# Expert weights laid out as one contiguous row block per partition in a one-core decoder layer

## Chip, cores and metric

The kernel runs on one core of one Trainium2 chip. The metric is the device time of one execution in microseconds (us): the median of 3 runs was 569.26 us, with 567.73 and 569.27 as the lowest and the highest.

## What is computed

One layer of a hybrid trunk on 256 tokens of width 1024, all float32. First comes a mixer with three branches (a gated MLP, a differential attention, a stick-breaking attention), merged and added to the input. Then comes the part that the change touches, a mixture of 16 experts:

```python
xn = rms_norm(h, norm_ffn_gain)
h1 = silu(einsum('td,edf->tef', xn, w1)) * einsum('td,edf->tef', xn, w3)
y  = einsum('tef,efd->td', h1 * gate[:, :, None], w2)
x  = rms_norm(h + y, final_gain)
```

D is 1024 and the experts' inner width F is 512. Each token uses two of the 16 experts; a router that works in groups of four chooses them and gives the gates. Each expert has w1 and w3 of 1024 x 512 and w2 of 512 x 1024, so 2 MB each.

## The kernel before

**The mixer** takes the first half of the time and is left as it is, apart from what it hands over: the residual rows h_sb (2 tiles of 128 tokens x 1024). Its weights come through the first 4 of the 8 slots of a ring of 2 MB slots in SBUF; the experts use all 8.

**Normalization and routing.** DVE writes the normalized rows xn = h_sb * rs * gain, two instructions of 128x1024 at line 968. Behind them on the same queue stands the whole router arithmetic (lines 1000 to 1121), some 60 small dependent instructions that wait first for ACT's exponentials at line 693. TensorE waits for their results: for the chosen experts at L1416, then for the selection matrix `sel` (L1068) at the first gathers, then for the plan (L1121). The plan is a table of passes: a pass works on one pair of experts and up to 64 tokens of each. With these inputs there are 9 passes for the 8 pairs. The kernel puts the number and the pair of each pass in registers, and every engine loops over the passes.

**A pass on TensorE** (`expert_pass`, lines 1452 to 1505) is in this order:

- the product with w1 of both experts (`two_experts`, L1440, 8 contraction tiles of 128 rows, 32 matmuls in the profile for the 16 calls, since each float32 call shows as two),
- two transposes of `sel` and the gate sums (L1467, L1469),
- the product with w3 (again L1440),
- half of the next pass's gather of columns 0 to 511 (L1427, 8 entries), a matmul of xn with the 0/1 matrix `sel`,
- four transposes of `he` (L1484), for which it waits on DVE's `he` at L1134,
- the other half of that gather,
- the two products with w2, for output columns 0 to 511 (b = 0) and 512 to 1023 (b = 1), in 4 contraction tiles each (L1440),
- the scatter of the results onto the token rows (L1503), with the gather of columns 512 to 1023 in between.

DVE's `he` at L1134 is the product of w3's result in PSUM (bank 7), the gate and silu: one instruction of 128x512, issued after the wait for w3's last matmul.

**Layout.** A contraction tile k of w1 is the rows k*128 to k*128+127, one in each partition: `"(k p) n -> p k n"`. In SBUF partition p so holds 8 pieces of 512 floats (2 KB), which lie 256 KB apart in HBM. xn's columns k*128 to k*128+127 are that tile's features. w2's 512 rows make 4 tiles in the same way.

**SP issues the loads.** A whole w1 matrix is one transfer (`expert_chunk`, L370). w3 comes in two by contraction tiles (`w3_chunk`, L377), w2 in two by output columns (`w2_chunk`, L384): the left half of the columns, then the right. After the first pairs, SP waits in `next_w3_w2` for the last w3 product of a pair, issues the four w3 halves of the next pair, waits for y_done of b = 0, issues the two left halves of w2, waits for y_done of b = 1 and issues the two right halves. `next_w1` comes before or behind it. TensorE waits for the left halves (`w2_left`) before b = 0 and for the right ones (`slot_full`) before b = 1.

Of the kernel before, what the change touches and what calls it, by code (L numbers as in the profile page):

```python
# [22 lines left out]
ALU = mybir.AluOpType  # L23
# [3 lines left out]
P = 128  # L27
# [5 lines left out]
def trunk(nc, x, norm_mix_gain, w_in, gmlp_w_s, gmlp_b_s, gmlp_v_gain, diff_lambda, diff_subln_gain,  # L33
          w_up_a, w_up_b, w_up_c, w_out, norm_ffn_gain, router_w, router_bias,
          moe_w1, moe_w3, moe_w2, final_gain, out):
    T, D = x.shape[1], x.shape[2]
    TT, KD = T // P, D // P
# [8 lines left out]
    KF = F // P  # L46
# [83 lines left out]
    with ExitStack() as ctx:  # L130
# [3 lines left out]
        def sem(name):  # L134
            return ctx.enter_context(nc.semaphore(name))
# [89 lines left out]
        PJ, UP, SC, TR, OV = 0, 2, 4, 6, 7  # L225

        slot_full = [sem(f"slot_full{s}") for s in range(RING)]
        w2_left = [sem(f"w2_left{e}") for e in range(2)]
        w3_top = [sem(f"w3_top{e}") for e in range(2)]
        ld_x = [sem(f"ld_x{a}") for a in range(TT)]  # L230
        ld_gain, ld_small, ld_ws, ld_ffn, ld_final, first_half = (
# [91 lines left out]
        def col(c, n=1):  # L323
            return st[:, c:c + n]
# [36 lines left out]
        @block.sync  # L361
        def _(sp):
            for a in range(TT):
                sp.dma_start(h_sb[:, a, :], x[0, a * P:(a + 1) * P, :]).then_inc(ld_x[a], 16)
            sp.dma_start(gain[:, :], norm_mix_gain[0].partition_broadcast(P)).then_inc(ld_gain, 16)
            for event in events:
                sp.sem_inc(event, 1)
            def expert_chunk(j, matrix, idx):

                sp.dma_start(ring[:, j, :].rearrange("p (k n) -> p k n", n=matrix.shape[3]),  # L370
                             matrix[0, idx].rearrange("(k p) n -> p k n", p=P)).then_inc(slot_full[j], 16)

            def w3_chunk(e, idx, b):

                ks = slice(b * KD // 2, (b + 1) * KD // 2)
                dst = ring[:, W3_SLOTS[e], :].rearrange("p (k n) -> p k n", n=F)[:, ks, :]
                sp.dma_start(dst, moe_w3[0, idx].rearrange("(k p) n -> p k n", p=P)[:, ks, :])\  # L377
                    .then_inc(slot_full[W3_SLOTS[e]] if b else w3_top[e], 16)

            def w2_chunk(e, idx, b):  # L380

                cols = slice(b * 512, (b + 1) * 512)
                dst = ring[:, W2_SLOTS[e], :].rearrange("p (k n) -> p k n", n=D)[:, :, cols]
                sp.dma_start(dst, moe_w2[0, idx].rearrange("(k p) n -> p k n", p=P)[:, :, cols])\  # L384
                    .then_inc(slot_full[W2_SLOTS[e]] if b else w2_left[e], 16)

            for i in range(NC):
                if i >= MIX_RING:
                    sp.wait_ge(*unit_read(last_unit[i - MIX_RING]))
                dst = ring[:, i % MIX_RING, :].rearrange("p (k n) -> p k n", k=chunks[i].shape[1])  # L390
                if i == 0:
                    sp.dma_start(dst[:, :, 0:HALF], chunks[i][:, :, 0:HALF]).then_inc(first_half, 16)
                    sp.dma_start(dst[:, :, HALF:CW], chunks[i][:, :, HALF:CW]).then_inc(slot_full[0], 16)
                else:
                    sp.dma_start(dst, chunks[i]).then_inc(slot_full[i % MIX_RING], 16)

            def mixer_left(j):

                if j < MIX_RING:
                    last = last_unit[max(i for i in range(NC) if i % MIX_RING == j)]  # L400
                elif j < MIX_RING + 2:
                    last = max(q for q in range(NU) if q % HI_RING // 2 == j - MIX_RING)
                else:
                    last = set_unit(SETS - 1, 1) if j == MIX_RING + 2 else set_unit(3, 2)
                sp.wait_ge(*unit_read(last))

            for e in range(2):
                mixer_left(W1_SLOTS[0][e])
                expert_chunk(W1_SLOTS[0][e], moe_w1, e)
            for e in range(2):  # L410
                mixer_left(W3_SLOTS[e])
                for b in range(2):
                    w3_chunk(e, e, b)
            for e in range(2):
                mixer_left(W2_SLOTS[e])
                for b in range(2):
                    w2_chunk(e, e, b)
            for e in range(2):
                mixer_left(W1_SLOTS[1][e])
                expert_chunk(W1_SLOTS[1][e], moe_w1, 2 + e)  # L420

            def next_w1(p, odd, passes):
                sp.wait_ge(w1_done, passes + 1)
                for e in range(2):
                    expert_chunk(W1_SLOTS[odd][e], moe_w1, 2 * p + 4 + e)

            def next_w3_w2(p, passes):
                sp.wait_ge(w3_done, passes + 1)  # L430
                for b in range(2):
                    for e in range(2):
                        w3_chunk(e, 2 * p + 2 + e, b)
                for b in range(2):
                    sp.wait_ge(y_done, 2 * passes + b)
                    for e in range(2):
                        w2_chunk(e, 2 * p + 2 + e, b)

            sp.wait_ge(planned, 1)
            with sp.Fori(0, PAIRS // 2 - 1) as pp:  # L440
                for odd in range(2):
                    p = pp * 2 + odd
                    passes = planned_value(sp, UP_TO, p, 1, PASSES)
                    w1_first = planned_value(sp, W1_FIRST, p, 0, 3)
                    with sp.If(w1_first > 0):
                        next_w1(p, odd, passes)
                        next_w3_w2(p, passes)
                    with sp.Else():
                        next_w3_w2(p, passes)
                        next_w1(p, odd, passes)  # L450
            with sp.Fori(PAIRS - 2, PAIRS - 1) as p:
                passes = planned_value(sp, UP_TO, p, 1, PASSES)
                next_w3_w2(p, passes)
            for a in range(TT):
                sp.wait_ge(rows_ready, a + 1)
                sp.dma_start(out[0, a * P:(a + 1) * P, :], xn[:, a, :]).then_inc(stored, 16)
            sp.wait_ge(stored, 16 * TT)
# [275 lines left out]
        def _(dve):  # L733
# [231 lines left out]
            dve.tensor_scalar(col(NRS, TT), col(RS, TT), -1.0, None, ALU.mult).then_inc(nrs_ready, 1)  # L965
            dve.wait_ge(ld_ffn, 16)
            for a in range(TT):
                dve.scalar_tensor_tensor(out=xn[:, a, :], in0=h_sb[:, a, :], scalar=col(RS + a),
                                         in1=gain[:, :], op0=ALU.mult, op1=ALU.mult).then_inc(xn2_ready, 1)


            n_step = [0]
# [151 lines left out]
            def expert_pass(n):  # L1124
                pair = planned_value(dve, PAIR, n + 1, 0, PAIRS - 1)
                nth = planned_value(dve, NTH, n + 1, 0, T // J)
                dve.wait_ge(gt_turned, n + 2)
                dve.wait_ge(gated_ready, n + 2)
                select(pair, nth)
                gate_rows(pair, n + 1)  # L1130
                dve.wait_ge(silu_ready, n + 2)
                dve.wait_ge(gt_ready, n + 2)
                dve.wait_ge(w3_done, n + 2)
                dve.scalar_tensor_tensor(out=he, in0=bank[:, 7, :], scalar=gate_col[:, :], in1=silu,  # L1134
                                         op0=ALU.mult, op1=ALU.mult).then_inc(he_ready, 1)
                for b in range(2):
                    dve.wait_ge(ye_a, 2 * n + 2 + b)
                    cols = slice(b * 512, (b + 1) * 512)
                    dve.tensor_tensor(ye_lo[:, cols], bank[:, 7 - b, :], ye_hi[:, cols].bitcast(F32),  # L1139
                                      ALU.subtract).then_inc(ye_d, 1)  # L1140
                gathered_rows(n + 1)
# [16 lines left out]
        def _(pe):  # L1158
# [274 lines left out]
            def two_experts(dst, lhsT, rhs, tiles, second_half=()):  # L1433

                for k in range(tiles):
                    if k == 4:
                        for wait in second_half:
                            pe.wait_ge(*wait)
                    for e in range(2):
                        last = pe.matmul(bank[e * J:(e + 1) * J, dst, :], lhsT[:, k, e * J:(e + 1) * J],  # L1440
                                         rhs[e][:, k, :], start=(k == 0), stop=(k == tiles - 1))
                return last
# [9 lines left out]
            def expert_pass(n):  # L1452
# [33 lines left out]
                gather(0, (2, 3))  # L1486

                pe.wait_ge(heT_ready, n + 2)
                for left in w2_left:
                    pe.wait_ge(left, pair * 16 + 16)  # L1490
                w2 = matrices(W2_SLOTS, KF)
                for b in range(2):
                    if b:
                        landed(W2_SLOTS, pair * 16 + 16)
                    two_experts(7 - b, heT, [w[:, :, b * 512:(b + 1) * 512] for w in w2], KF).then_inc(y_done, 1)

                for b in range(2):
                    for ready, y in ((ye_a, ye_hi), (ye_d, ye_lo)):
# [35 lines left out]
```

## Time and profile before

| what | value |
|---|---|
| median of 3 runs | 569.26 us |
| the profiled execution, its own time | 570.32 us |
| its span (first to last instruction) | 568.6 us |
| mean granted TensorE clock | 0.969 |
| busy: TensorE / weight loads | 531.2 us (93%) / 349.7 us (61%) |
| busy: DVE / ACT / POOL | 208.5 us (37%) / 172.5 us (30%) / 12.6 us (2%) |
| moved by DMA | 145.19 MB, mean 255 GB/s |

The profile is of one execution. "Busy" is the time in which at least one instruction of the engine runs; of TensorE the ends are modelled. The two numbers of a partly filled stretch, busy time and the rate of the DMA, are means over the stretch; the expert stage begins at about 303.7 us and its last matmul ends at about 560.1 us.

### The profile page before, as it was taken

The numbers are of one execution on the slowest core, as the hardware profiler recorded it, in microseconds if no ns is written. First come the engines' busy times: TensorE is split into PE (matmuls) and PEld (weight loads), VectorE is DVE, ScalarE is ACT, GpSimd is POOL, SyncE is SP. The second block draws the span as 40 slices with busy tenths as digits, with TensorE's granted clock in tenths as the row PEclk, the third lists the DMA queues.
The fourth block names the chain that finished last, engine by engine and source line by source line (L and its number), as shares of the span: only waits on it lengthen the run. The fifth ranks groups of instructions, "written<-read, shape, count | busy, mean of one in ns | idle before, by whom it ended". The sixth has DMA issues, their size and how long they took to land.

```text
span 568.6 us, 7202 instructions
## 1 busy us (share of the span) xinstructions
PE 531.2 (93%) x2804; PEld 349.7 (61%) x2805; DVE 208.5 (37%) x314; ACT 172.5 (30%) x259; POOL 12.6 (2%) x29
## 2 busy tenths in 40 slices
PE   2899999789899999999988999999999999999994
PEld 2898998677678888887854444444444544454442
DVE  3667676647334485465281111111111111111113
ACT  4454557735722253542220101010101011111113
POOL 7000000000000000000000000000000000000000
PEclk9999999979959999999978999999999999999998
DMA  8984445232320571969880998999929979999971
GB/s 258 369 312 158 166 170 187 97 114 63 120 114 1 179 266 61 386 227 369 311 310 0 329 387 299 390 387 387 387 93 344 387 288 391 387 387 386 387 290 74
DMA packets 71092, 145.19 MB, mean 255 GB/s; under 512 B 1888, under 2 KB 3952, under 8 KB 71072
## 3 DMA queue, kind: packets, MB, share of 16 engines
q1 hardware_dynamic: 70416, 143.14, 69.4%
q0 software_dynamic: 656, 1.78, 1.0%
q8 instruction: 13, 0.21, 0.2%
q14 instruction: 7, 0.06, 0.0%
HBM read 143.87 MB, written 1.05 MB: 255 GB/s over the span
## 4 chain that ended last, share of the span: by engine, by line
PE 87%; DVE 5%; ACT 4%; DMA 2%; issue 2%; SPq 0%; DVEq 0%; ACTq 0%
PE bank L1440 34%; PE bank L1199 25%; PE bank L1186 10%; PE bank L1427 7%; PE bank L1503 3%; DMA ring<-in_w_in 2%; DVE ring_lo L750 1%; PE bank L1323 1%; PE bank L1322 1%; PE bank L1484 1%; PE bank L1297 1%; PE bank L1402 1%; PE bank L1467 1%; ACT diff L605 1%; PE bank L1469 1%
## 5 line engine op out<-in xcount | busy, mean ns | idle before, releaser
L1440 PE MATMUL bank<-ring,work 128*64 128x512 f32 x864 | 193.1, 600 | 3.6 <-issue 3.3
L1440 PEld LDWEIGHTS bank<-ring,work 128*64 128x64 f32 x864 | 62.2, 138 | 115.5 <-issue 114.3
L750 DVE TENSOR_TENSOR ring_lo<-ring,w_hi 128x2048 fp32r<-128x2048 f32 x38 | 86.1, 2286 | 26.6 <-ACT w_hi L548 26.6
L548 ACT ACTIVATE w_hi<-ring 128x2048 fp32r<-128x2048 f32 x37 | 70.3, 1909 | 72.9 <-PE bank L1199 42.3
L1427 PEld LDWEIGHTS bank<-work,xn 128*128 128x128 f32 x320 | 39.2, 194 | 9.2 <-issue 7.3
L1427 PE MATMUL bank<-work,xn 128*128 128x128 f32 x320 | 41.7, 280 | 0.0
L1139 DVE TENSOR_TENSOR ye_lo<-bank,ye_hi 128x512 fp32r<-128x512 f32 x18 | 12.4, 691 | 77.5 <-ACT ye_hi L715 77.5
L1199 PE MATMUL bank<-w_hi,x_hi 128*128 128x512 f32 x144 | 39.3, 395 | 0.4 <-DVE work L785 0.4
L1199 PE MATMUL bank<-w_hi,x_lo 128*128 128x512 f32 x144 | 38.5, 390 | 0.0
L1199 PE MATMUL bank<-ring_lo,x_hi 128*128 128x512 f32 x144 | 38.5, 390 | 0.0
L705 ACT ACTIVATE work<-bank 128x512 f32<-128x512 f32 x9 | 5.4, 597 | 96.8 <-PE bank L1440 96.8
L1068 DVE TENSOR_TENSOR work<-iota,work 128x256 f32 (+1 forms) x10 | 4.3, 425 | 75.1 <-PE bank L1469 75.0
L1199 PEld LDWEIGHTS bank<-w_hi,x_hi 128*128 128x128 f32 x144 | 26.5, 188 | 6.8 <-issue 1.4
L1199 PEld LDWEIGHTS bank<-w_hi,x_lo 128*128 128x128 f32 x144 | 27.0, 188 | 5.7
L1199 PEld LDWEIGHTS bank<-ring_lo,x_hi 128*128 128x128 f32 x144 | 27.0, 188 | 5.7
L710 ACT ACTIVATE work<-bank 128x512 f32<-128x512 f32 x9 | 5.4, 597 | 73.6 <-PE bank L1484 73.6
L715 ACT ACTIVATE ye_hi<-bank 128x512 fp32r<-128x512 f32 x18 | 10.8, 597 | 52.5 <-PE bank L1440 52.5
L1134 DVE SCALAR_TENSOR_TENSOR work<-bank,gate_col,work 128x512 f32<-128x512 f32 x9 | 6.8, 751 | 53.1 <-PE bank L1440 53.1
L1186 PE MATMUL bank<-x_hi,w_hi 128*128 128x256 f32 x160 | 23.0, 301 | 2.8 <-DVE w_hi L766 2.8
L1186 PEld LDWEIGHTS bank<-x_hi,w_hi 128*128 128x128 f32 x160 | 21.3, 205 | 4.1 <-issue 3.9
L1186 PE MATMUL bank<-x_lo,w_hi 128*128 128x256 f32 x160 | 21.5, 289 | 0.0
L1186 PE MATMUL bank<-x_hi,ring_lo 128*128 128x256 f32 x160 | 20.8, 283 | 0.0
(239 smaller groups left out, 530.3 us busy)
## 6 DMA issues: line engine op xcount, KB each, us to landing
ring<-in_moe_w SPq DMA_DIRECT2D x64, 1024.0 KB, 13.9
ring<-in_moe_w SPq DMA_DIRECT2D x16, 2048.0 KB, 15.9
ring<-in_w_in SPq DMA_DIRECT2D x13, 2048.0 KB, 8.2
ring<-in_w_out SPq DMA_DIRECT2D x2, 2048.0 KB, 10.9
ring<-in_w_in SPq DMA_DIRECT2D x2, 1024.0 KB, 13.4
ring<-in_w_up_b SPq DMA_DIRECT2D x1, 2048.0 KB, 7.4
ring<-in_w_up_c SPq DMA_DIRECT2D x1, 2048.0 KB, 7.5
ring<-in_w_up_a SPq DMA_DIRECT2D x1, 2048.0 KB, 7.8
```

The source lines that it names most:

```text
L548: act.activation(hi(q), raw(q), ACT.Copy).then_inc(w_hi_ready, 1)
L605: act.activation(w, w, ACT.Exp, scale=-1.0).then_inc(c_abs, 1)
L715: act.activation(ye_hi[:, b * 512:(b + 1) * 512], bank[:, 7 - b, :], ACT.Copy).then_inc(ye_a, 1)
L750: dve.tensor_tensor(lo(q), raw(q), hi(q).bitcast(F32), ALU.subtract).then_inc(w_lo_ready, 1)
L1134: dve.scalar_tensor_tensor(out=he, in0=bank[:, 7, :], scalar=gate_col[:, :], in1=silu, op0=ALU.mult, op1=ALU.mult).then_inc(he_ready, 1)
L1139: dve.tensor_tensor(ye_lo[:, cols], bank[:, 7 - b, :], ye_hi[:, cols].bitcast(F32), ALU.subtract).then_inc(ye_d, 1)
L1186: ins = pe.matmul(dst[:, i * T:(i + 1) * T], w[:, k, i * P:(i + 1) * P], xp[:, k, :], start=(part + i + k == 0), stop=(part == 2 and k == ...
L1199: ins = pe.matmul(bank[:, b + a, :], sp[:, k0 + k, rows], w[:, k, :], start=(first and part + k == 0), stop=(last and part == 2 and k == 3))
L1297: pe.matmul(b[:, 0:W3], from_here[:, :], w, start=True, stop=False, skip_group_check=True)
L1427: ins = pe.matmul(bank[:, 4 + b, k * P:(k + 1) * P], xn[:, a, (4 * b + k) * P:(4 * b + k + 1) * P], sel[:, a * 2 * J:(a + 1) * 2 * J], sta ...
L1440: last = pe.matmul(bank[e * J:(e + 1) * J, dst, :], lhsT[:, k, e * J:(e + 1) * J], rhs[e][:, k, :], start=(k == 0), stop=(k == tiles - 1))
L1503: pe.matmul(bank[:, 2 * b + a, :], selT[:, a * P:(a + 1) * P], y[:, b * 512:(b + 1) * 512], start=False, stop=False, skip_group_check=True)
```

## The change

The contraction rows are dealt out differently. Partition p now takes the rows 8p to 8p+7 of w1 and w3 (one run of 16 KB in HBM) and the rows 4p to 4p+3 of w2 (16 KB). Tile k is then the rows k, k+8, k+16, ... So that the other operand matches, DVE writes xn with feature 8q+k at column k*128+q, and `he` with inner feature 4q+f at column f*128+q. In order of the features, each written element now lands 128 floats (512 B) behind the last; the reads stay contiguous.

w2 comes in two halves by contraction tiles (0 and 1, then 2 and 3, both of full width) instead of by columns. As both y products read both halves, SP waits once for y_done of b = 1 and then issues all four, and TensorE waits for the first half before b = 0 and for the second before the third tile of b = 0.

```diff
-                             matrix[0, idx].rearrange("(k p) n -> p k n", p=P)).then_inc(slot_full[j], 16)
+                             matrix[0, idx].rearrange("(p k) n -> p k n", p=P)).then_inc(slot_full[j], 16)
...
-                sp.dma_start(dst, moe_w3[0, idx].rearrange("(k p) n -> p k n", p=P)[:, ks, :])\
+                sp.dma_start(dst, moe_w3[0, idx].rearrange("(p k) n -> p k n", p=P)[:, ks, :])\
...
-                cols = slice(b * 512, (b + 1) * 512)
-                dst = ring[:, W2_SLOTS[e], :].rearrange("p (k n) -> p k n", n=D)[:, :, cols]
-                sp.dma_start(dst, moe_w2[0, idx].rearrange("(k p) n -> p k n", p=P)[:, :, cols])\
-                    .then_inc(slot_full[W2_SLOTS[e]] if b else w2_left[e], 16)
+                ks = slice(b * KF // 2, (b + 1) * KF // 2)
+                dst = ring[:, W2_SLOTS[e], :].rearrange("p (k n) -> p k n", n=D)[:, ks, :]
+                sp.dma_start(dst, moe_w2[0, idx].rearrange("(p k) n -> p k n", p=P)[:, ks, :])\
+                    .then_inc(slot_full[W2_SLOTS[e]] if b else w2_top[e], 16)
...
+                sp.wait_ge(y_done, 2 * passes + 1)
                 for b in range(2):
-                    sp.wait_ge(y_done, 2 * passes + b)
                     for e in range(2):
                         w2_chunk(e, 2 * p + 2 + e, b)
...
-                dve.scalar_tensor_tensor(out=xn[:, a, :], in0=h_sb[:, a, :], scalar=col(RS + a),
-                                         in1=gain[:, :], op0=ALU.mult, op1=ALU.mult).then_inc(xn2_ready, 1)
+                by_k = "p (q k) -> p q k"
+                dve.scalar_tensor_tensor(out=xn[:, a, :].rearrange("p (k q) -> p q k", k=KD),
+                                         in0=h_sb[:, a, :].rearrange(by_k, k=KD), scalar=col(RS + a),
+                                         in1=gain[:, :].rearrange(by_k, k=KD), op0=ALU.mult, op1=ALU.mult)                   .then_inc(xn2_ready, 1)
...
-                dve.scalar_tensor_tensor(out=he, in0=bank[:, 7, :], scalar=gate_col[:, :], in1=silu,
-                                         op0=ALU.mult, op1=ALU.mult).then_inc(he_ready, 1)
+                by_f = "p (q f) -> p q f"
+                dve.scalar_tensor_tensor(out=he.rearrange("p (f q) -> p q f", f=KF),
+                                         in0=bank[:, 7, :].rearrange(by_f, f=KF), scalar=gate_col[:, :],
+                                         in1=silu.rearrange(by_f, f=KF), op0=ALU.mult, op1=ALU.mult)                   .then_inc(he_ready, 1)
...
-                    if k == 4:
+                    if k == tiles // 2:
...
-                for left in w2_left:
+                for left in w2_top:
                     pe.wait_ge(left, pair * 16 + 16)
                 w2 = matrices(W2_SLOTS, KF)
+                w2_rest = [(slot_full[j], pair * 16 + 16 + 16 * before_experts(j)) for j in W2_SLOTS]
                 for b in range(2):
-                    if b:
-                        landed(W2_SLOTS, pair * 16 + 16)
-                    two_experts(7 - b, heT, [w[:, :, b * 512:(b + 1) * 512] for w in w2], KF).then_inc(y_done, 1)
+                    two_experts(7 - b, heT, [w[:, :, b * 512:(b + 1) * 512] for w in w2], KF,
+                                () if b else w2_rest).then_inc(y_done, 1)
```

## Rows read from the trace of the kernel before

**Rows 1.** The page: busy times, then GB/s in 40 slices of the span.
```profile
PE 531.2 (93%) x2804; PEld 349.7 (61%) x2805; DVE 208.5 (37%) x314; ACT 172.5 (30%) x259; POOL 12.6 (2%) x29
...
GB/s 258 369 312 158 166 170 187 97 114 63 120 114 1 179 266 61 386 227 369 311 310 0 329 387 299 390 387 387 387 93 344 387 288 391 387 387 386 387 290 74
```

**Rows 2.** Chain that ended last, last pass: start us, us, what.
```profile
539.53 7.02 PE bank L1440 x32
546.55 1.09 PE bank L1427 x8
547.64 0.52 PE bank L1484 x4
548.16 0.89 PE bank L1427 x8
549.05 7.02 PE bank L1440 x32
```

**Rows 3.** Waits, 303.7 to 560 us: engine line, releaser, us in total, times, longest.
```profile
PE bank L1440 <- issue: 3.3, 4, 2.6
```

**Rows 4.** Windows: stretch us, length, busy us (x) of PE, PEld, DVE, ACT, POOL, PEclk, DMA share, GB/s.
```profile
97.00:101.00 4.00, 4.00 (x19) 3.31 (x18) 1.79 (x4) 3.87 (x7) 0.00 (x0) 1.00 1.01 413
...
478.00:550.00 72.00, 71.71 (x376) 33.08 (x374) 8.95 (x15) 9.10 (x19) 0.00 (x0) 1.00 1.05 387
...
418.00:426.00 8.00, 7.92 (x39) 2.77 (x37) 0.68 (x1) 0.30 (x1) 0.00 (x0) 1.00 0.00 0
```

**Rows 5.** Timeline from 348.3 us, around `he`: start us, us, engine, line, op.
```profile
348.36 0.97 PEld L1427 LDWEIGHTS bank<-work,xn 128*128 128x128 f32 x8 [0.81 <-issue]
...
348.59 0.75 DVE L1134 SCALAR_TENSOR_TENSOR work<-bank,gate_col,work 128x512 f32<-128x512 f32 x1 [5.92 <-PE bank L1440]
348.68 2.51 SPq L377 DMA_DIRECT2D ring<-in_moe_w  x4
349.39 0.42 PEld L1484 LDWEIGHTS bank<-ident,work 128*128 128x128 f32 x4
```

**Rows 6.** Timeline of DVE, 284.6 to 288.5 us.
```profile
284.76 2.47 DVE L968 SCALAR_TENSOR_TENSOR xn<-h_sb,st,gain 128x1024 f32<-128x1024 f32 x2
...
287.30 0.12 DVE L996 TENSOR_SCALAR tab<-iota 128x16 f32<-128x16 f32 x1
287.58 0.18 DVE L996 TENSOR_SCALAR work<-work 128x32 f32<-128x32 f32 x1 [0.16 <-ACT work L693]
```

**Rows 7.** DVE groups by form, 280 to 304 us: busy us, mean ns; idle before.
```profile
L968 DVE SCALAR_TENSOR_TENSOR xn<-h_sb,st,gain 128x1024 f32<-128x1024 f32 x2 | 2.5, 1278 | 0.0
...
L1053 DVE SCALAR_TENSOR_TENSOR work<-work 128x16 f32<-128x16 f32 x2 | 0.3, 175 | 0.1
...
L993 DVE TENSOR_TENSOR work<-tab,iota 128x24 f32<-128x24 f32 x1 | 0.2, 177 | 0.0
```

**Rows 8.** The page: the group of `he` (L1134), mean ns behind its busy us.
```profile
L1134 DVE SCALAR_TENSOR_TENSOR work<-bank,gate_col,work 128x512 f32<-128x512 f32 x9 | 6.8, 751 | 53.1 <-PE bank L1440 53.1
```

**Rows 9.** Line L384, the w2 loads, 526 to 552 us: ns min/median/max, first and last start.
```profile
L384 SPq DMA_DIRECT2D ring<-in_moe_w x4: 2502/2546/2585, 529.6 to 537.4; - x4
...
DMA to landing us min/median/max: 14.1/14.3/14.4
```

**Rows 10.** Chain that ended last, from 297 us; the first product of passes 1 to 3.
```profile
297.07 4.01 PE bank L1427 x32
301.08 2.62 issue
303.70 8.78 PE bank L1440 x32
...
333.62 7.09 PE bank L1440 x32
...
362.01 7.09 PE bank L1440 x32
```

**Rows 11.** Windows, the first pass's slow stretch, columns as in rows 4.
```profile
304.50:308.00 3.50, 3.50 (x12) 1.20 (x10) 0.00 (x0) 0.00 (x0) 0.00 (x0) 0.53 0.00 0
```

More of the change, by code:

```diff
@@ L227, in trunk @@
         slot_full = [sem(f"slot_full{s}") for s in range(RING)]
-        w2_left = [sem(f"w2_left{e}") for e in range(2)]
+        w2_top = [sem(f"w2_top{e}") for e in range(2)]
         w3_top = [sem(f"w3_top{e}") for e in range(2)]
```

## The prediction

> **What bounds the kernel now.** I read the page first. TensorE is busy 93% of the span; but in the second half the DMA engines move a steady 387 GB/s too [rows 1]. So the question is which of the two the expert stage waits for. The chain that ended last answers it: through the passes it stays on TensorE with no transfer in it, one group starting where the last ended [rows 2] (there are nine passes of the same pattern). The waits agree: from the first pass to the end, TensorE's own idle time at its costliest line, L1440, is 3.3 us in four places, 2.6 of them ahead of the first product, and a transfer released none of it [rows 3]. Last, do the transfers slow the matmuls? In 72 us at a full 387 GB/s TensorE is busy 71.71, and in 8 us without any transfer 7.92 [rows 4]; a w2 or w3 product takes 7.02 us either way. So the weights are loaded in time, by a small margin, and TensorE sets the pace. What the change can alter is what TensorE waits for: DVE's `he` in each pass, DVE's xn ahead of the router, and the landing of w2.
>
> **The loads.** The same bytes come in the same number of transfers; only the runs in HBM grow. This trace has loads with longer rows, the mixer's w_up with 4 KB rows, at 413 GB/s where the 2 KB rows of the experts get 387 [rows 4]. I expect 387 to 413 GB/s, and a gain of zero from it: what hides it is TensorE's pass of 362.01 - 333.62 = 28.4 us [rows 10], which waits for no transfer now. Only if TensorE did wait would it be worth something.
>
> **SP's wait and TensorE's earlier need for w2.** SP drops one wait and the first two w2 transfers go out behind y_done of b = 1 instead of b = 0, half of a 7.02 us product later, so 3.5 us. On SP only w2 and, in most pairs, the next w1 stand behind that wait. Do the DMA engines run dry? In the pass shown SP starts on w3 at 348.68 [rows 5]; four transfers of 1 MB at 387 GB/s last 10.8 us, to 359.5 at the earliest, and y_done of b = 1 comes 9.5 us behind the end of w3's product at 348.4 (2.5 us of gather and transposes and 7.02 [rows 2]), at 357.9. So the queue still holds work. At the other end, the last w2 transfer is issued at 537.4 and lands 14.3 us later, at 551.7 [rows 9]. Today its data is first read halfway through the 7.02 us, at 549.05 + 3.51 = 552.56: a lead of 0.9 us. With the change it is read after two of b = 0's four tiles, at 549.05 + 1.76 = 550.81: 0.9 us too late if all else stood still. It doesn't: TensorE comes later by all that is added below (about 4 us by then), and 413 GB/s over the 72 us would bring the landing forward by 4.5 us. I cost it at zero, with 0.9 as its upper end if neither holds; below zero is excluded, since nothing waits there now.
>
> **`he`, nine times.** DVE starts at 348.59 and ends at 349.34; the weight loads of the gather that stands between end at 348.36 + 0.97 = 349.33, and those of the transposes of `he` start at 349.39 [rows 5]. So `he` is exactly as long as its cover: any nanosecond more is on TensorE's path, in each of 9 passes. Work behind it moves along and regains nothing.
>
> **xn, two instructions.** They end at 287.23; the three short ones that follow end at 287.42, and the next one waited 0.16 us for ACT before it started at 287.58 [rows 6]. So of what the two grow by, 0.16 us is hidden and the rest goes into the router's chain and through it into TensorE, which waits for the chosen experts, then for the selection matrix and the plan [rows 10]. POOL, which also waits for xn, only loads the final gain, needed at the end.
>
> **The price of a scattered write.** No instruction of this size in the trace writes elements that lie apart. An element costs (1278 - 751) / 512 = 1.03 ns in contiguous order [rows 7, 8]. Lower bound: no extra. The nearest rows are on this side, though weak: L1053 writes pairs with gaps in between, 16 elements in 175 ns, and L993 reads single floats 256 B apart, 24 elements in 177 ns [rows 7], both as short as contiguous ones; but 16 or 24 elements would show a price badly, and none of them writes singly. Upper bound: each element takes a second slot, so `he` costs what twice the elements cost: +0.53 us, and an xn +1.05. The sum is then 9 x 0.53 + 2 x 1.05 - 0.16 = 6.7 us; at the lower bound it is 0. I take two thirds of a slot, 0.69 ns: every element of both instructions is alone in its place, which none of the cheap rows has, so I go nearer to the upper end. That is 9 x 0.35 = 3.2 for `he` and 2 x 0.70 - 0.16 = 1.2 for xn, together 4.4 us.
>
> The Trainium skill, "Vector Engine (DVE) Microarchitecture Reference", section "Measured stream behaviour on trn2", speaks against this change: a DVE stream keeps its rate only in runs of at least two adjacent words, and a write that hops 4 KiB at each element cost 1.71 instead of 1.05 ns per column. By an estimate from that page the sum would be 9 x 0.34 + 2 x 0.67 - 0.16 = 4.2 us. The same table has 2.50 ns for a write that steps 24 words; by that the sum would be 9.5 us and the time 578.8. No row of this trace shows either.
>
> **Against the clock of the measurement.** The profiled execution took 570.32 us, 1.06 above the median of 569.26 (its span is 568.6). The terms are differences within it, so I add them to the median: 569.26 + 4.4 = 573.7 us. 0.3%, about what a measurement of this kernel can tell from no change, is 1.7 us; it is passed when the extra price exceeds a quarter of a slot (9 h + 4 h - 0.16 = 1.7 with h = 0.14 us for `he`).
>
> **Rivals.**
>
> - *A full slot or more* (0.25): `he` +0.53 or above, 576.0 us. For it: 512 B is a regular stride that may hit the same part of memory again and again; against it, nothing in the trace.
> - *Scattered writes are free, TensorE sets the pace as before* (0.14): 569.3. For it are the short rows of L1053 and L993. To it belongs the case that the transfers are still cut into 2 KB pieces: the same time.
> - *Faster, by the clock of the first pass* (0.07): the first w1 product takes 8.78 us against 7.09 in the second pass [rows 10], since from 304.5 to 308 the granted clock is at 0.53, in large part the level of 1.2 instead of 2.4 GHz [rows 11]. It follows TensorE's pauses during routing and ahead of the plan. If DVE's price is near zero and the changed timing spares this stretch, 1.7 us go: 567.6. It decides only while the extra price is under a quarter of a slot; against it, nothing in the change shortens the pauses.
> - *The transfers become the bound* (0.07): if row blocks load 5% more slowly than 387 GB/s, the 72 us of full load stretch by 3.6, and with the 0.9 by which w2 would be late 4.5 us come out: 573.8 even with writes for free. Against it are the 413 GB/s with longer rows [rows 4].
>
> **Numbers.** My forecast of 573.7 (571.0 to 575.5 by itself, a third to one slot) has 0.47. Slower by over 0.3% is that plus 0.25 and 0.07: 0.79; within 0.3%: 0.14; faster: 0.07. The range goes from 568.9, to take in the free case, to 577.7: a full slot (576.0) and one more stretch at the low clock (1.7).
>
> **What would show it.** L1134 at about 1.10 us instead of 0.75, L968 at about 1.98 instead of 1.28, L1427's first half followed by an idle TensorE ahead of L1484 of about 0.35 us, nine times; the first pass starting 1.2 us later. The rate of the DMA rises towards 413 GB/s with gaps between the bursts, and no wait of L1440 is released by a transfer. I am wrong if L1134 stays under 0.9 us, if TensorE waits for w2 at L1440, or if a pass without `he`'s delay isn't 28.4 us long.

## The result and the profile after

The changed kernel takes 573.44 us, the median of 4 runs (572.56 to 574.37), against 568.50 us for the kernel before in its now 4 runs. The ratio is 1.0084, with a 95% interval from 1.0061 to 1.0107: slower by 4.8 us, with 3.5 to 6.1 as the interval's ends. Forecast were 573.7 us and 4.4 us more.

The page of the changed kernel has the busy times (the line that answers to the first of [rows 1]), GB/s in 40 slices, the DMA packets, the shares of the chain by line, and the group of `he`, which is now line 1137 (its mean ns stands behind its busy us):

```profile
PE 532.7 (93%) x2804; PEld 351.3 (61%) x2805; DVE 213.0 (37%) x314; ACT 172.4 (30%) x259; POOL 12.6 (2%) x29
...
GB/s 258 372 302 152 169 169 191 96 109 71 122 101 1 195 247 83 391 246 351 317 263 15 397 425 229 410 423 419 321 14 403 424 220 397 429 422 428 421 68 74
DMA packets 32181, 145.19 MB, mean 254 GB/s; under 512 B 1889, under 2 KB 3953, under 8 KB 21921
...
PE bank L1444 33%; PE bank L1203 24%; PE bank L1190 10%; PE bank L1431 5%; PE bank L1507 3%; DMA ring<-in_w_in 2%; DVE work L1137 2%; DVE ring_lo L750 1%; PE bank L1488 1%; PE bank L1327 1%; PE bank L1326 1%; PE bank L1301 1%; PE bank L1471 1%; ACT diff L605 1%; PE bank L1473 1%
...
L1137 DVE SCALAR_TENSOR_TENSOR work<-bank,gate_col,work 128x512 f32<-128x512 f32 x9 | 10.0, 1108 | 53.1 <-PE bank L1444 53.1
```

Two things are seen at once. The loads did what the change says: over half of the packets are gone (71092 before), and the twelve full slices of the second half show 397 to 429 GB/s, seven of them above 420, where mostly 387 stood before. And `he` grew from 751 to 1108 ns and now stands in the chain that sets the end.

The timeline around it, in the pass that [rows 5] show of before:

```profile
349.57 0.97 PEld L1431 LDWEIGHTS bank<-work,xn 128*128 128x128 f32 x8 [0.81 <-issue]
...
349.80 1.10 DVE L1137 SCALAR_TENSOR_TENSOR work<-bank,gate_col,work 128x512 f32<-128x512 f32 x1 [5.91 <-PE bank L1444]
...
350.95 0.42 PEld L1488 LDWEIGHTS bank<-ident,work 128*128 128x128 f32 x4 [0.41 <-DVE work L1137]
```

The weight loads end at 350.54, DVE at 350.90: the transposes start at 350.95 and not at once. The chain that ended last shows what a pass costs now (the first two products stand for passes 1 and 2; the last line is the start of pass 3):

```profile
306.25 7.09 PE bank L1444 x32
...
334.83 7.09 PE bank L1444 x32
...
363.56 7.09 PE bank L1444 x32
```

From 334.83 to 363.56 are 28.73 us, where it was 28.39 [rows 10]: 0.34 more. The mean of passes 2 to 8, from the same chains, is 28.65 us against 28.30. The router's side, on DVE, against [rows 6]:

```profile
285.58 3.82 DVE L969 SCALAR_TENSOR_TENSOR xn<-h_sb,st,gain 128x1024 f32<-128x1024 f32 x2
...
289.44 0.13 DVE L998 TENSOR_SCALAR tab<-iota 128x16 f32<-128x16 f32 x1
289.60 0.18 DVE L998 TENSOR_SCALAR work<-work 128x32 f32<-128x32 f32 x1
```

xn takes 3.82 us for the two, 2.47 before, and the next step waits for DVE itself (289.57 to 289.60) and no longer 0.16 us for ACT. From the first xn to that step are 4.02 us instead of 2.82: 1.20 more. Last, the issues of w2's last four halves and the time to their landing, against [rows 9]:

```profile
L384 SPq DMA_DIRECT2D ring<-in_moe_w x4: 328/421/433, 531.5 to 532.9; - x4
...
DMA to landing us min/median/max: 9.2/12.3/15.2
```

SP issues each in 0.4 us where it took 2.5, and the last lands no later than 532.9 + 15.2 = 548.1 us. The last w2 product starts at 553.09, and the second half is first read 1.76 us into it, at 554.85. The lead of 0.9 us became one of at least 6.7.

### The profile page after: what moved, and what is told of

Same layout as the page of the kernel before. It is cut to its first block, busy times and chain, and to the rows that moved or that the text cites. A ratio compares the mean times of both kernels' runs of the same rounds, so it can differ in the third digit from the quotient of the medians.

```text
span 572.6 us, 7183 instructions
## 1 busy us (share of the span) xinstructions
PE 532.7 (93%) x2804; PEld 351.3 (61%) x2805; DVE 213.0 (37%) x314; ACT 172.4 (30%) x259; POOL 12.6 (2%) x29
## 4 chain that ended last, share of the span: by engine, by line
PE 84%; DVE 7%; ACT 4%; DMA 2%; issue 2%; DVEq 0%; SPq 0%; ACTq 0%
PE bank L1444 33%; PE bank L1203 24%; PE bank L1190 10%; PE bank L1431 5%; PE bank L1507 3%; DMA ring<-in_w_in 2%; DVE work L1137 2%; DVE ring_lo L750 1%; PE bank L1488 1%; PE bank L1327 1%; PE bank L1326 1%; PE bank L1301 1%; PE bank L1471 1%; ACT diff L605 1%; PE bank L1473 1%
## 5 line engine op out<-in xcount | busy, mean ns | idle before, releaser
L1137 DVE SCALAR_TENSOR_TENSOR work<-bank,gate_col,work 128x512 f32<-128x512 f32 x9 | 10.0, 1108 | 53.1 <-PE bank L1444 53.1
L1190 PEld LDWEIGHTS bank<-x_lo,w_hi 128*128 128x128 f32 x160 | 21.0, 202 | 0.0
```

Source lines behind the costliest of these rows:

```text
L1137: dve.scalar_tensor_tensor(out=he.rearrange("p (f q) -> p q f", f=KF), in0=bank[:, 7, :].rearrange(by_f, f=KF), scalar=gate_col[:, :], in1 ...
L1190: ins = pe.matmul(dst[:, i * T:(i + 1) * T], w[:, k, i * P:(i + 1) * P], xp[:, k, :], start=(part + i + k == 0), stop=(part == 2 and k == ...
```

## The experiments

Each was timed in 5 rounds beside the kernel before, which gave 568.6 to 569.0 us, except the probe, which ran once.

**One part at a time.** e1 and e2 split loads from writes, e3 and e4 split the two writes. In all four the order of the features and that of the weight rows don't match somewhere, so they sum other products; the instructions are the same in number and size.

e1 is the changed kernel with this edit; e3 has only the edit of xn, and e4 only that of `he`:

```diff
-                dve.scalar_tensor_tensor(out=xn[:, a, :].rearrange("p (k q) -> p q k", k=KD),
-                                         in0=h_sb[:, a, :].rearrange(by_k, k=KD), scalar=col(RS + a),
-                                         in1=gain[:, :].rearrange(by_k, k=KD), op0=ALU.mult, op1=ALU.mult)                   .then_inc(xn2_ready, 1)
+                dve.scalar_tensor_tensor(out=xn[:, a, :], in0=h_sb[:, a, :], scalar=col(RS + a),
+                                         in1=gain[:, :], op0=ALU.mult, op1=ALU.mult).then_inc(xn2_ready, 1)
...
-                dve.scalar_tensor_tensor(out=he.rearrange("p (f q) -> p q f", f=KF),
-                                         in0=bank[:, 7, :].rearrange(by_f, f=KF), scalar=gate_col[:, :],
-                                         in1=silu.rearrange(by_f, f=KF), op0=ALU.mult, op1=ALU.mult)                   .then_inc(he_ready, 1)
+                dve.scalar_tensor_tensor(out=he, in0=bank[:, 7, :], scalar=gate_col[:, :], in1=silu,
+                                         op0=ALU.mult, op1=ALU.mult).then_inc(he_ready, 1)
```

e2 is the kernel before with both parts of it the other way round.

> The row-block loads, the w2 halves by contraction tile and the moved waits stay; DVE writes both tensors contiguously as before, so features and weight rows don't match and the outputs are of another sum. If the scattered writes are the whole cost: ratio 1.000 (568.5 us, within 0.3%), the DMA still at about 420 GB/s, L1137's successor at 0.75 us, no idle TensorE ahead of the transposes of he. If the loads or the later w2 requests cost something as well (rival): 1 to 2 us slower, with a wait at a w2 product or slower matmuls.

> The loads, w2 halves and waits of before; DVE's scattered writes of the change (again another sum). If the writes are the whole cost: 9 x 0.36 + 2 x 0.71 - 0.16 = 4.5 us, 573.0 us, ratio 1.008, like the changed kernel. If the new loads carry part of the cost: under 572. If the new loads saved something that the writes hid: above 574.

> The change with xn written contiguously. Nine delays of TensorE by 0.36 us less the few hundredths of cover: 3.2 us, so 571.7 us, ratio 1.0056. The rival that he's delay is absorbed elsewhere and that the cost sits ahead of the passes: under 570.

> The change with he written contiguously. 2 x 0.71 - 0.16 = 1.3 us through the router's chain: 569.8 us, ratio 1.002. The clock rival: the later chain moves the stretches at the low clock; if they leave the first w1 product (7.09 instead of 8.78 us), and nothing else slows, 568.1; if they catch more work than before, up to 571.5.

| run | median us | ratio | 95% interval |
|---|---|---|---|
| e1 loads only | 570.02 | 1.0016 | 0.9998 to 1.0034 |
| e2 writes only | 574.09 | 1.0101 | 1.0084 to 1.0117 |
| e3 loads and `he` | 573.08 | 1.0082 | 1.0056 to 1.0108 |
| e4 loads and xn | 570.36 | 1.0028 | 1.0012 to 1.0044 |

The writes alone give the whole loss and the loads alone none that stands clear of zero; a cost of up to 1.9 us isn't excluded by e1's times. e2's 5.7 us (4.8 to 6.6) lie a little above the 4.5 expected, and its 574.09 us just past the 574 that was to mean that the new loads save something. e1's trace gives neither a cost nor a saving a place. TensorE is as busy as before while the transfers run, and never waits for one (a window of e1; the columns are those of [rows 4]):

```profile
478.00:550.00 72.00, 71.69 (x376) 33.15 (x374) 8.95 (x15) 8.61 (x19) 0.00 (x0) 1.00 0.93 392
```

Before it was 71.71 of 72 [rows 4]. e3's 4.7 us (3.2 to 6.1) hold the 3.2 expected at their lower end; e4's 1.6 us (0.7 to 2.5) hold 1.3.

The chains of the traces are sharper than the times, since the part ahead of the experts differs from execution to execution: the first xn starts between 282.89 and 285.72 us, and within that span also under kernels with the same loads. The last step of the chain (DVEq is DVE's sequencer), here of before and of the changed kernel:

```profile
564.20 1.19 DVEq L130
```

```profile
568.23 1.19 DVEq L130
```

Measured from the start of the first product to the start of that step, in us:

| trace | `he` written | first product | to the last step |
|---|---|---|---|
| before | contiguous | 8.78 | 260.50 |
| e1 loads only | contiguous | 8.78 | 260.49 |
| e4 loads and xn | contiguous | 7.09 | 258.84 |
| e3 loads and `he` | scattered | 8.78 | 263.63 |
| changed kernel | scattered | 7.09 | 261.98 |
| e2 writes only | scattered | 7.09 | 261.90 |

Between rows with the same first product, `he` costs 3.1 us, and the loads 0.01 less and 0.08 more. So the new loads neither cost nor save time in the expert stage, and what e2 and e3 show beyond the expected has no place there.

**The clock rival** is real in the traces, but it doesn't decide. The chain of e4 and of e1, from the end of the router to the first product:

```profile
298.70 4.91 PE bank L1429 x32
...
305.34 7.09 PE bank L1442 x32
```

```profile
297.87 4.18 PE bank L1427 x32
...
304.51 8.78 PE bank L1440 x32
```

With xn scattered, the last stretch at the low clock lies over the first gathers (4.91 instead of 4.18 us) and not over the first product, which takes 7.09 instead of 8.78. The windows show it, of before and then of the changed kernel (the clock is the third number from the end; 0.50 is the level of 1.2 GHz, 1.00 that of 2.4):

```profile
298.00:302.00 4.00, 3.08 (x28) 2.89 (x26) 2.86 (x14) 0.60 (x1) 0.00 (x0) 1.00 0.00 0
306.00:310.00 4.00, 4.00 (x16) 1.58 (x14) 0.00 (x0) 0.00 (x0) 0.00 (x0) 0.74 0.00 0
```

```profile
298.00:302.00 4.00, 4.00 (x15) 2.87 (x15) 3.55 (x19) 0.00 (x0) 0.00 (x0) 0.50 0.01 4
306.00:310.00 4.00, 3.75 (x18) 1.61 (x20) 0.00 (x0) 0.00 (x0) 0.00 (x0) 1.00 0.00 0
```

So the profiled execution of e4 has nearly the span of before (568.5 us), and that of the changed kernel is 572.6, only 4.0 above 568.6. In the profiled executions xn's scatter costs next to nothing: from the first xn to the last step of the chain are 279.44 us before, 279.28 in e1 and 279.51 in e4. The first product starts 1.7 us later, by xn and by the slower gathers, and gives back 1.69. In all seven traces in which DVE scatters xn (the changed kernel, e2, e4, e5, e8, e9, e11) the product is spared. With xn contiguous it isn't in before, e1 and e3, but is in e7 and e10 below; in e6, where POOL scatters xn, it isn't. Whether the later xn brings this about isn't shown. What the clock did in the runs without a profile isn't known; their medians show a loss for e4.

**What a scattered element costs.** The probe puts ten instructions of the form of `he` behind the passes, twice over; only the patterns differ.

```diff
+            both = xn[:, :, :].rearrange("p a (g e) -> p (a g) e", e=8)
+            f4, g4 = "p (q f) -> p q f", "p (q f) -> p f q"
...
+                probe(flat[:, 0:512], src, s1)
+                probe(flat[:, 0:512].rearrange("p (f q) -> p q f", f=4), src.rearrange(f4, f=4), s1.rearrange(f4, f=4))
+                probe(flat[:, 0:480].rearrange("p (f q) -> p q f", f=20), src[:, 0:480].rearrange(f4, f=20), s1[:, 0:480].rearrange(f4, f=20))
+                probe(xn[:, :, :].rearrange("p a (b n) -> p n (a b)", b=2)[:, 0:128, :], src.rearrange(f4, f=4), s1.rearrange(f4, f=4))
+                probe(both[:, :, 0:2], src.rearrange("p (g e) -> p g e", e=2), s1.rearrange("p (g e) -> p g e", e=2))
+                probe(both[:, :, 0:8:4], src.rearrange("p (g e) -> p g e", e=2), s1.rearrange("p (g e) -> p g e", e=2))
+                probe(flat[:, 0:1024:2], src, s1)
+                probe(flat[:, 0:512].rearrange("p (f q) -> p f q", f=4), src.rearrange(g4, f=4), s1.rearrange("p (f q) -> p f q", f=4))
+                probe(flat[:, 0:512].rearrange("p (f q) -> p f q", f=4), src.rearrange("p (f q) -> p f q", f=4), s1.rearrange(g4, f=4))
+                probe(flat[:, 0:512].rearrange("p (f q) -> p f q", f=4), src.rearrange(g4, f=4), s1.rearrange(g4, f=4))
```

In words: contiguous; single writes in steps of 128 (the form of `he`), of 24 and of 512 floats; pairs every 8 floats; single writes in steps of 4 and of 2; then contiguous writes with reads in steps of 4, from PSUM, from SBUF, from both.

> The changed kernel with 20 more DVE instructions ahead of the final norm, on the form of he (128x512, bank 7 and silu), each in another pattern and with a wait for the last; they overwrite xn tiles that nothing reads any more. Contiguous: 0.75 us. Scattered by 128 floats: 1.11. If the price is one per write that is alone in its place, single writes in steps of 2 floats cost as much, 1.1, those of 24 and 512 floats too, and pairs in steps of 8 floats cost 0.75. If it is a matter of the step's size (a rival), the columns differ. Reads in steps of 4 floats: 0.75 from PSUM if only writes pay; about 1.1 from SBUF if reads pay alike. Some 20 us longer in all.

The timeline of DVE in this run, one line for each, in the order of the diff:

```profile
561.44 0.75 DVE L1155 SCALAR_TENSOR_TENSOR xn<-bank,gate_col,work 128x512 f32<-128x512 f32 x1
562.22 1.10 DVE L1155 SCALAR_TENSOR_TENSOR xn<-bank,gate_col,work 128x512 f32<-128x512 f32 x1
563.36 1.34 DVE L1155 SCALAR_TENSOR_TENSOR xn<-bank,gate_col,work 128x480 f32<-128x480 f32 x1
564.73 1.09 DVE L1155 SCALAR_TENSOR_TENSOR xn<-bank,gate_col,work 128x512 f32<-128x512 f32 x1
565.86 0.75 DVE L1155 SCALAR_TENSOR_TENSOR xn<-bank,gate_col,work 128x512 f32<-128x512 f32 x1
566.64 1.12 DVE L1155 SCALAR_TENSOR_TENSOR xn<-bank,gate_col,work 128x512 f32<-128x512 f32 x1
567.80 0.75 DVE L1155 SCALAR_TENSOR_TENSOR xn<-bank,gate_col,work 128x512 f32<-128x512 f32 x1
568.59 0.75 DVE L1155 SCALAR_TENSOR_TENSOR xn<-bank,gate_col,work 128x512 f32<-128x512 f32 x1
569.37 1.11 DVE L1155 SCALAR_TENSOR_TENSOR xn<-bank,gate_col,work 128x512 f32<-128x512 f32 x1
570.52 1.11 DVE L1155 SCALAR_TENSOR_TENSOR xn<-bank,gate_col,work 128x512 f32<-128x512 f32 x1
```

My expectation was wrong in two points: single writes in steps of 2 are free, and a step of 24 floats costs more than the others. A step of 4, 128 or 512 floats costs 0.34 to 0.37 us for 512 elements, 0.7 ns each; pairs cost nothing. For steps of 24, 480 contiguous elements would take about 0.75 - 32 x 0.00103 = 0.72 us, so 0.62 us more, 1.3 ns each. Reads from SBUF in steps of 4 cost the same as writes, reads from PSUM nothing. This is the table of the Trainium skill's "Vector Engine (DVE) Microarchitecture Reference", section "Measured stream behaviour on trn2", in its main line (runs of two adjacent words are free, hops of single words cost about 0.65 cycles each): the runs agree, with 0.7 ns. Its costlier step of 24 words is there too. Its sentence that a port is at full rate only in runs of two or more adjacent words doesn't hold here: single writes in steps of 2 take 0.75 us.

**Giving `he` back its cover.** If TensorE idles only because `he` outlasts the gather in front of its transposes, more gather in front should hide it.

```diff
                 gather(0, (0, 1))
+                gather(1, (0, 1))
                 pe.wait_ge(he_ready, n + 2)
...
-                            gather(1, range(4))
+                            gather(1, (2, 3))
```

> The whole change, with TensorE's first half of the gather of columns 512 to 1023 taken from the scatter and put ahead of the transposes of he. Theory (TensorE idles only because he outlasts 0.97 us of weight loads): the cover is then twice as long, the idle time ahead of the transposes of he goes from 3.7 us to 0, a pass is 28.4 instead of 28.7 us, and the time falls by 9 x 0.34 = 3.1 us against the changed kernel, to about 570.4 (ratio 1.003 to before). Rival (he's length also delays ACT's copy of its transposes or DVE's later work): a new idle time ahead of the w2 product and no gain, 573.4.

It is slower than the change: 576.26 us, ratio 1.0131 (1.0105 to 1.0156). Neither theory had this. The chain of a pass of e5:

```profile
342.25 7.02 PE bank L1444 x32
349.27 1.98 PE bank L1431 x16
351.25 0.44 PE bank L1489 x4
351.69 0.89 PE bank L1431 x8
352.58 7.02 PE bank L1444 x32
359.60 1.60 PE bank L1508 x6
361.20 0.89 PE bank L1431 x8
362.09 0.46 PE bank L1508 x2
362.55 1.08 issue
```

The idle time ahead of the transposes is gone, as expected, and a new one of 1.08 us (0.92 to 1.09 over the passes) stands at the pass's end, released by nothing that the trace names. My reading is that the end of a pass had been the cover for TensorE's own sequencer: behind the wait for `ye_lo` of b = 1 it runs the loop's end, two register loads and a branch before it can issue the next product. In this pass `ye_lo` is done at 360.96 and the product starts at 363.62, 2.66 us later. e11 tests this with one more register load in the changed kernel.

```diff
                 odd = planned_value(pe, ODD, n, 0, 1)
+                planned_value(pe, NTH, n, 0, T // J)
```

> The changed kernel with one more register load from the plan at the head of TensorE's pass, whose value is not used. It tests why e5 lost: TensorE's sequencer passes the wait for ye_lo of b = 1 and then needs some 2.6 us for the loop's end, its two register loads and the branch before it can issue the next w1 product, which until now was just covered by the work queued behind that wait. If so, the extra load (0.5 to 1 us) is not hidden: the gap ahead of the w1 product grows from 0.2 to 0.7 us or more in each of 8 passes, 4 to 8 us longer (577.5 to 581.5). If the gap in e5 is the wait for a transfer or for the copies of the gathered rows: no more than 1 us longer, 574.4 or less.

580.97 us, ratio 1.0215 (1.0193 to 1.0238): 7.5 us more than the changed kernel, and the idle time reappears in the same place, 0.83 to 0.98 us a pass (chain of e11):

```profile
335.02 0.47 PE bank L1508 x2
335.49 0.83 issue
336.33 7.09 PE bank L1444 x32
```

The changed kernel's chain has at most 0.21 us there. So the head of the pass is bound by the sequencer with about nothing to spare; that e5's idle time is the same one is inferred from this, not measured by itself. Work may be moved on TensorE only where it leaves the tail of the pass as long as it is.

**Moving xn to POOL**, on top of e5:

```diff
+            for a in range(TT):
...
+                pool.tensor_scalar(xn_k, h_sb[:, a, :].rearrange(by_k, k=KD), col(RS + a), None,
+                                   ALU.mult).then_inc(xn_pool, 1)
+                pool.wait_ge(xn_pool, a + 1)
+                pool.tensor_tensor(xn_k, xn_k, gain[:, :].rearrange(by_k, k=KD), ALU.mult).then_inc(xn2_ready, 1)
```

> As e5, and xn's rows are scaled, multiplied and scattered on POOL, which idles there, while DVE goes straight to the router. The 1.3 us of xn are off the path if POOL is done before the first gathers at about 297 us (it has 11 us): 569.0 us or a little under, like the kernel before (ratio 1.000 to 1.002). If POOL is slower than that, the first gathers wait for it and the ratio is above 1.003.

581.20 us, ratio 1.0220 (1.0188 to 1.0252): worse than e5 by 4.9 us. POOL was done in time, but it held DVE up (timelines of POOL and of DVE in e6):

```profile
286.72 2.85 POOL L521 TENSOR_TENSOR xn<-xn,gain 128x1024 f32<-128x1024 f32 x1
...
287.10 2.52 DVE L999 TENSOR_TENSOR work<-work,rbias 128x32 f32<-128x32 f32 x1
```

A DVE instruction of 32 elements, 192 ns in the kernel before, takes 2.52 us and ends at 289.62, just behind POOL's at 289.57. There are two such, and some of 0.6 to 1.0 us, in the very chain that TensorE waits for. The clock has a part too: e6's first product takes 8.78 us and e5's 7.09, 1.7 of the 5.5 us between the two profiled executions.

**Letting TensorE read in steps.**

```diff
-                                        xn[:, a, (4 * b + k) * P:(4 * b + k + 1) * P],
+                                        xn[:, a, :].rearrange("p (q k) -> p k q", k=KD)[:, 4 * b + k, :],
...
-                    ins = pe.transpose(bank[:, 6, f * P:(f + 1) * P], he[:, f * P:(f + 1) * P], ident[:, :])
+                    ins = pe.transpose(bank[:, 6, f * P:(f + 1) * P], he.rearrange("p (q f) -> p f q", f=KF)[:, f, :], ident[:, :])
```

> The row-block loads, but both DVE writes contiguous; TensorE picks the order in its weight loads instead, which read xn in steps of 8 floats (gathers) and he in steps of 4 (transposes). The computation is the reference's. If a stepped weight load costs nothing: 568.5 to 569, ratio 1.000. If it costs per element as DVE's writes do (0.7 ns for each of 128 columns, 0.09 us a load): 36 loads of he and 320 of xn grow by 0.09 us each, where they aren't hidden by the matmuls, up to 30 us more.

602.37 us, ratio 1.0587 (1.0560 to 1.0614). A weight load of xn in steps of 8 floats takes 335 ns at the median instead of 192, one of `he` in steps of 4 takes 210 instead of 140 (one line each of the two sources in e7):

```profile
L1427 PEld LDWEIGHTS bank<-work,xn x320: 312/335/338, 296.4 to 591.2; 128*128 128x128 f32 x160
```

```profile
L1484 PEld LDWEIGHTS bank<-ident,work x36: 196/210/307, 320.8 to 577.2; 128*128 128x128 f32 x36
```

That is 0.14 us more for each of xn's loads where 0.09 was expected. 320 x 0.14 us are 46 us, and some 33 show, about what was called the most: little is hidden behind the gathers' own matmuls.

**Choosing steps that are free.** e9 keeps the change, writes `he` contiguously and reads PSUM in steps of 4; ACT writes silu in the new order. e10 also lays out w1 and w3 by pairs of rows, so that xn is written contiguously and read in steps of 2.

The edit of e9:

```diff
-                act.activation(silu, bank[:, 6, :], ACT.Silu).then_inc(silu_ready, 1)
+                act.activation(silu.rearrange("p (f q) -> p q f", f=KF),
+                               bank[:, 6, :].rearrange("p (q f) -> p q f", f=KF), ACT.Silu).then_inc(silu_ready, 1)
...
-                by_f = "p (q f) -> p q f"
-                dve.scalar_tensor_tensor(out=he.rearrange("p (f q) -> p q f", f=KF),
+                by_f = "p (q f) -> p f q"
+                dve.scalar_tensor_tensor(out=he.rearrange("p (f q) -> p f q", f=KF),
                                          in0=bank[:, 7, :].rearrange(by_f, f=KF), scalar=gate_col[:, :],
-                                         in1=silu.rearrange(by_f, f=KF), op0=ALU.mult, op1=ALU.mult)                   .then_inc(he_ready, 1)
+                                         in1=silu.rearrange("p (f q) -> p f q", f=KF),
...
```

What e10 has besides, w1's load and the write of xn (w3's loads in the same manner):

```diff
-                sp.dma_start(ring[:, j, :].rearrange("p (k n) -> p k n", n=matrix.shape[3]),
-                             matrix[0, idx].rearrange("(p k) n -> p k n", p=P)).then_inc(slot_full[j], 16)
+                sp.dma_start(ring[:, j, :].rearrange("p (h n) -> p h n", h=4),
+                             matrix[0, idx].rearrange("(h p k) n -> p h (k n)", p=P, k=2)).then_inc(slot_full[j], 16)
...
+                def turned(ap, k):
+                    return ap.rearrange("p (h q k) -> p h k q", h=4, k=2)[:, :, k, :]
+                for k in range(2):
+                    ins = dve.scalar_tensor_tensor(
+                        out=xn[:, a, :].rearrange("p (h k q) -> p h k q", h=4, k=2)[:, :, k, :],
+                        in0=turned(h_sb[:, a, :], k), scalar=col(RS + a), in1=turned(gain[:, :], k),
...
```

> The whole change, but he is written contiguously: DVE reads w3's result from PSUM in steps of 4 floats, which the probe showed to be free (0.75 us), and ACT writes silu in the permuted order, 7 us before DVE needs it. Theory: L1137's successor at 0.75 us, no idle time ahead of the transposes of he, 9 x 0.34 = 3.1 us less than the changed kernel: 570.4, ratio 1.002 to 1.004 (xn's scatter is left). Rival (ACT's scattered write reaches the path): silu is waited for and the gain is smaller.

> As e9, and w1 and w3 are laid out by pairs of rows (four runs of 4 KB in each partition), so that xn is written contiguously and read in steps of 2 floats, in two instructions for each tile of 4 x 128 elements. If steps of 2 cost nothing for reads as they did for a write in the probe: four instructions of 0.75 us, 3.0 instead of 2.56 us before, 0.3 us beyond the cover of 0.16: 569.2 us, ratio 1.000 to 1.002, the DMA at about 413 GB/s. If reads in steps of 2 cost what steps of 4 do: 1.1 us each, ratio 1.004.

e9: 569.69 us, ratio 1.0021 (1.0006 to 1.0036). e10: 568.69 us, ratio 0.9998 (0.9982 to 1.0014). Both as expected. They were timed on one occasion, so they also give xn's share: e9, which still scatters xn, is 1.2 us (0.3 to 2.0) above before, e10, which doesn't, 0.1 below (1.0 below to 0.8 above). The groups by form in e10:

```profile
L705 ACT ACTIVATE work<-bank 128x512 f32<-128x512 f32 x9 | 9.6, 1064 | 93.9 <-PE bank L1450 93.9
L1142 DVE SCALAR_TENSOR_TENSOR work<-bank,gate_col,work 128x512 f32<-128x512 f32 x9 | 6.8, 751 | 53.1 <-PE bank L1450 53.1
...
L972 DVE SCALAR_TENSOR_TENSOR xn<-h_sb,st,gain 128x512 f32<-128x512 f32 x4 | 2.7, 747 | 0.0
```

The scatter went to ACT, which pays for it (597 to 1064 ns) where nobody waits; DVE is back at 751 ns. e10 has longer runs in HBM (4 KB for w1 and w3, 8 KB for w2) at no price that the times show, but it doesn't beat the kernel before: there was nothing to gain on the transfers.

## Why the prediction was right

- **The bound.** TensorE set the pace and no transfer was waited for: e1, with all of the new loads and none of the new writes, is within 0.34% of before, its expert stage takes 260.49 us against 260.50, and the faster transfers bought no time. The rate, foreseen at 387 to 413 GB/s, reached about 420, a little above that.
- **w2's later request and earlier use** cost nothing: the landing is at least 6.7 us ahead of the first use. The reason given, the faster transfers and the later TensorE, held; the first was larger than thought.
- **`he`, nine times.** Foreseen 0.35 us each with no cover, 3.2 us. The instruction grew by 0.357 us, a pass by 0.35 in the mean, and the expert stage by 3.1 (table above). e9, which undoes this part alone, is 3.75 us below the changed kernel, though the two were timed on different occasions (0.63% of the time of before, by the two ratios 3.6 us).
- **xn.** Foreseen 2 x 0.70 - 0.16 = 1.2 us. Measured 1.20 on DVE's queue, 0.7 to 2.5 us in e4 and 0.3 to 2.0 in e9. How much of it reaches the end is less sure than these agree: in the profiled executions the spared first product gives it all back, and the prediction had this recovery only in a rival, not in its sum.
- **The price of a write.** Two thirds of a slot, 0.69 ns, was chosen; the runs say 0.7. The bounds said for a third to one slot, 571.0 and 575.5 us, don't follow from the sum, which gives 571.4 and 576.0; nothing hangs on it. The case of a full slot or more falls for this stride, though not for a step of 24 floats, where it is 1.3 ns.
- **The rivals.** Free writes fell by the 1108 ns. The transfers as the bound fell by e1. The clock rival named something that the traces do show, a first product of 7.09 us instead of 8.78, but its condition, a price under a quarter of a slot, wasn't met. It argued that nothing in the change shortens TensorE's pauses; the stretch moved all the same. It also explains why the profiled executions lie only 4.0 us apart: the first product starts 2.55 us later, gives back 1.69, and nine delays of 0.35 are added. Of the 2.55, 0.82 is a later end of the mixer, less than that end differs between traces of kernels with the same loads, 1.20 is xn, and the rest is the slower gathers' share.

The 4.8 us measured by the ratio and the 4.4 of the sum agree within the interval of 3.5 to 6.1. That the forecast of 573.7 us is only 0.3 off is in part luck: it started from 569.26, the median of three runs, where the median of four is 568.50. So is the closeness of the 0.69 ns, which was a choice between bounds and not read from a row.

## What to carry to other kernels

A layout that makes the transfers better hands its permutation to some engine; look at that instruction's cover first, since here 0.36 us on a 0.75 us instruction went through in full nine times, while 8% more speed of the transfers was worth nothing. Where a permutation must be paid, put it in a place that is free (a read from PSUM, steps of two floats, an engine nobody waits for), and test the pattern before the layout is chosen. Before work is moved forward on an engine that loops, ask what the tail of the loop was covering, the engine's own register loads and branch among it.

## What the runs showed of the hardware

- DVE reads PSUM in steps of 4 floats at full rate (0.75 us for 128x512), SBUF not (1.11 us). A single write in steps of 2 floats is free (0.75), in steps of 4 not (1.12).
- Weight loads of TensorE, 128x128 float32, pay for steps (medians): 192 to 335 ns in steps of 8 floats, 140 to 210 in steps of 4.
- A POOL TENSOR_TENSOR on SBUF stretched a DVE instruction of 0.19 to 2.52 us. The Trainium skill says so in "SBUF — State Buffer", section "SBUF: two separate sides": the two engines share a port pair as an exclusive lock, held for a whole instruction by whichever starts first, and a DVE instruction with two SBUF inputs needs it against a GpSimd one that reads SBUF. The trace agrees: POOL's started first, at 286.72 us, and DVE's ended 0.05 us behind it.
- One more register load at the head of TensorE's pass made the kernel 7.5 us longer, 0.8 us for each of the 9 passes.
- SP issued each w2 transfer of 1 MB with 8 KB runs in 0.33 to 0.43 us. With 2 KB runs it took 0.37 to 4.2 us, 2.5 for each of the last four. That full queues held it up isn't shown; no trace has their fill.
